# Experts' weights in a ring of their own: one stage of a two-block transformer kernel recounted

### What does this kernel compute?

```python
def moe_ffn(h, w_router, router_bias, w_up, w_down):
    ...                       # each token picks 2 of 16 experts
    padded = (counts + MOE_BLOCK - 1) // MOE_BLOCK * MOE_BLOCK     # MOE_BLOCK = 128
    ...
    blk_e = jnp.minimum(jnp.searchsorted(pad_end, jnp.arange(n_blocks) * MOE_BLOCK, side='right'), N_EXPERTS - 1)
    xs = jnp.concatenate([xt, jnp.zeros((1, D), xt.dtype)], axis=0)[slot_tok]
    xs = xs.reshape(n_blocks, MOE_BLOCK, D)

    def expert_block(args):
        xb, e = args
        gate, up = jnp.split(jnp.matmul(xb, w_up[e]), 2, axis=-1)      # 1024 -> 2 x 512
        return jnp.matmul(jax.nn.silu(gate) * up, w_down[e])           # 512 -> 1024

    ys = lax.map(expert_block, (xs, blk_e)).reshape(n_slots, D)
    out = jnp.zeros((T + 1, D), h.dtype).at[slot_tok].add(ys * slot_w[:, None].astype(ys.dtype))
```

### What does the change do?

The expert stage gets its own ring of `ES` = 12 slabs, `ERING`, in the part of `arena` that holds `MT` and `YG` after the stage, and its own semaphores (`e_full`, `e_used`, `e_mfull`, `e_afull`, `e_mout`, `e_aout`), whose counts begin at zero. Tiles and slabs of the stage are taken out of the program's counts, and `count_skipped` goes. POOL gathers five blocks and then two per round. In the loop it copies the list of row numbers to a fixed place (`XIDX`) first. SP loads three slabs for the stages behind (`pp` and what follows) into the old ring between block 3's slabs and the loop. PE waits for all earlier readers of banks 0 to 7 once before the stage, and for the four last readers once behind it. Matmuls, transposes, copies and their order are as they were.

```diff
+ES = 12
+        LAST = 3
-        def count_skipped(eng, rounds, counts):
-            with eng.Fori(rounds, MORE_ROUNDS) as i:
-                for s, each, base in counts:
-                    eng.wait_ge(s, i * each + base)
-                    eng.sem_inc(s, each)
+        ERING = arena[:, _o["MT"]:_o["MT"] + ES * SLAB * P]
+        XIDX = arena[:, MISC + 95 + 3 * NB:MISC + 97 + 3 * NB].bitcast(I32)
...
-            def loads(b, e, part_, at, i=None):
-                for j in range(8 if part_ == "up" else 4):
-                    row = e * 12 + (m0 + j + (0 if part_ == "up" else 8))
-                    load(m0 + at + j, row, i, 24)
+            def loads(e, slab0, n, row0, i=None):
+                for j in range(n):
+                    slab = slab0 + j
+                    if slab >= ES:
+                        sp.wait_ge(e_used, lin(i, 24, slab - ES + 1))
+                    row = e * 12 + (m0 + row0 + j)
+                    sp.dma_start(ERING[:, (slab % ES) * SLAB * P:(slab % ES + 1) * SLAB * P],
+                                 w_stream[bass.ds(row, 1)].rearrange("o p n -> p (o n)"))\
+                        .then_inc(e_full[slab % ES], 16)
...
             for b in (1, 2, 3):
-                loads(b, expert(b), "up", 12 * b - 4)
-                loads(b - 1, expert(b - 1), "down", 12 * b + 4)
+                loads(expert(b), up_slab(b), 8, 0)
+                loads(expert(b - 1), down_slab(b - 1), 4, 8)
+            back = -12 * EXPERTS
+            for slab in range(m0, m0 + NS - 1):
+                load(slab, slab - back)
...
-            count_skipped(sp, rounds, [(slab_full[n], 6 * 16, 16 * ((before - n + NS - 1) // NS)) for n in range(NS)])
-            loads(NB - 1, expert(3, rounds, 3), "down", 12 * NB - 4)
-            run(SLAB0["pp"], NSLABS, 12 * (NB - EXPERTS))
+            loads(expert(LAST, rounds, LAST), down_slab(LAST, True), 4, 8, rounds)
+            run(m0 + NS - 1, NSLABS, back)
...
-            def wide(t, lhs, i=None):
-                m_read(pe, t - 4, i, 8)
+            def wide(t, lhs, slab0, i=None):
+                if t >= 4:
+                    em_read(pe, t - 4, i)
                 for k, w_ in enumerate(lhs):
-                    w = weights(4, i, 24)
-                    mm = pe.matmul(mbank(t)[:, :], w_, w, start=(k == 0), stop=(k == len(lhs) - 1))
-                    signal(mm, m_full if k == len(lhs) - 1 else None)
+                    slab = slab0 + k // 2
+                    if k % 2 == 0:
+                        pe.wait_ge(e_full[slab % ES], lin(i, 32, 16 * (slab // ES + 1)))
+                    at = (slab % ES) * SLAB * P + (k % 2) * S
+                    mm = pe.matmul(bank[t % 4][:, :], w_, ERING[:, at:at + S], start=(k == 0), stop=(k == len(lhs) - 1))
+                    if k % 2 == 0 and slab > 0:
+                        mm.then_inc(e_used, 1)
+                mm.then_inc(e_mfull, 1)
...
-            count_skipped(pe, rounds, [(m_full, 8, T0["moe"] + 14), (a_full, 8, A0["moe"] + 18),
-                                       (slab_used, 24, SLAB0["moe"] + 43)])
-            act_transposes(NB - 1)
-            down(NB - 1)
+            act_transposes(LAST, rounds)
+            down(LAST, rounds, True)
+            for n in range(4):
+                em_read(pe, down_tile(LAST, True) - 2 + n, rounds)
...
-            for b in range(NB - 1):
+            def gather(b, i=None):
                 if b >= 2:
-                    a_ready(pool, xt_tile(b - 2) + 2)
-                    pool.wait_ge(xg_loaded[b % 2], 16 * (b // 2))
+                    ea_ready(pool, xt_tile(b - 2) + 2, i)
+                    pool.wait_ge(xg_loaded[b % 2], lin(i, 16, 16 * (b // 2)))
+                index = IDX[:, b:b + 1]
+                if i is not None:
+                    index = XIDX[:, b % 2:b % 2 + 1]
+                    pool.tensor_copy(index, IDX[:, bass.ds(i * 2 + b, 1)]).then_inc(x_index, 1)
+                    pool.wait_ge(x_index, i * 2 + (b - 4))
...
+            for b in range(5):
+                gather(b)
+            rounds = rounds_to_run(pool)
+            with pool.Fori(0, rounds) as i:
+                gather(5, i)
+                gather(6, i)
```

More of the change, by code:

```diff
@@ L819, in block_of_slots @@
                 down(b - 1, i)
+            for m in range(4, C8):
+                m_read(pe, T0["pg"] + m)
+            for n in range(5, C8):
+                a_read(pe, A0["xtok1"] + n)
+            a_read(pe, A0["count"])
             x_transposes(0)
@@ L1349, in _ @@
                 finish(4, i)
[L1350 to L1354 removed]
+            finish(LAST, rounds, True)
             norm_act("ln2")
@@ L2535, in _stream @@
     b += ffn(1)
-    rows = NSLABS - 12 * (NB - EXPERTS)
+    rows = NSLABS + 12 * EXPERTS
     assert len(b) == rows * SLAB, (len(b), rows * SLAB)
```

130 lines of the change are left out of this document (69 added, 61 removed).

### Where does the old version spend its time?

The page is one execution under the profiler, slowest core; times in us unless marked ns, Lnnn a source line. Parts: engine busy times, 40 slices in busy tenths (PEclk is TensorE's granted clock), DMA queues, the critical chain, the costliest instruction groups (busy, mean ns, idle before and its releaser), DMA issues.

```text
span 2862.8 us, 28558 instructions
## 1 busy us (share of the span) xinstructions
PE 2678.7 (94%) x9438; PEld 1695.0 (59%) x9438; DVE 1182.0 (41%) x2142; ACT 549.6 (19%) x1164; POOL 100.3 (4%) x122
## 2 busy tenths in 40 slices
PE   7998999997898887699999999999999889999998
PEld 3444444483333333488864688875854446888757
DVE  2046663241011001664637566651240474666413
ACT  2034001030000000221322222210121341222101
POOL 0000000001000001000002000000000110000000
PEclk9999999998999999799999999999999999999999
DMA  3223221234888777122211222222422002222223
GB/s 119 73 70 141 77 73 66 74 118 139 269 286 267 268 274 259 67 89 89 84 56 45 92 78 88 88 85 84 146 67 73 30 0 96 88 87 84 86 96 125
DMA packets 90544, 321.79 MB, mean 112 GB/s; under 512 B 10016, under 2 KB 12080, under 8 KB 90448
## 3 DMA queue, kind: packets, MB, share of 16 engines
q1 hardware_dynamic: 80096, 283.26, 29.2%
q0 software_dynamic: 5216, 17.53, 2.0%
q10 hardware_dynamic: 5152, 19.92, 1.8%
HBM read 298.57 MB, written 22.04 MB: 112 GB/s over the span
## 4 chain that ended last, share of the span: by engine, by line
PE 54%; DVE 4%; ACT 1%; DMA 1%; issue 1%; DVEq 0%; POOL 0%; ACTq 0%; SPq 0%; POOLq 0%
PE bank L909 26%; PE bank L516 16%; PE bank L963 2%; PE bank L1090 2%; PE bank L888 2%; ACT R L1180 1%; PE bank L972 1%; PE bank L611 1%; DVE stat L1583 1%; DVE R L1598 1%; PE bank L1021 1%; PE bank L559 1%; DMA ring<-w_stream 0%; PE bank L857 0%; DVE bank L1577 0%
## 5 line engine op out<-in xcount | busy, mean ns | idle before, releaser
L516 PE MATMUL bank<-arena,ring 128*128 128x256 f32 (+2 forms) x1856 | 571.0, 467 | 5.3 <-DMA ring<-w_stream 2.7
L516 PEld LDWEIGHTS bank<-arena,ring 128*128 128x128 f32 x1856 | 352.4, 190 | 218.7 <-issue 187.4
L516 PE MATMUL bank<-X,ring 128*128 128x512 f32 x944 | 413.2, 596 | 6.9 <-ACT X L1125 5.8
L782 PE MATMUL bank<-ring,arena 128*128 128x512 f32 x768 | 360.7, 616 | 55.3 <-DMA ring<-w_stream 54.0
L909 PE MATMUL bank<-SQ,arena 128*128 128x256 f32 x1488 | 341.4, 379 | 0.0
L516 PEld LDWEIGHTS bank<-X,ring 128*128 128x128 f32 x944 | 180.1, 191 | 233.9 <-issue 232.3
L909 PEld LDWEIGHTS bank<-SQ,arena 128*128 128x128 f32 x1488 | 282.7, 190 | 38.5
L782 PEld LDWEIGHTS bank<-ring,arena 128*128 128x128 f32 x768 | 142.1, 194 | 261.5 <-issue 141.5
L909 PE MATMUL bank<-X,ring 128*128 128x256 f32 x992 | 234.9, 379 | 0.0
L909 PEld LDWEIGHTS bank<-X,ring 128*128 128x128 f32 x992 | 188.4, 190 | 26.4 <-issue 0.9
L909 PE MATMUL bank<-SQ,ring 128*128 128x256 f32 x496 | 117.3, 379 | 0.9 <-DVE R L2150 0.9
(11 more groups left out here) (321 smaller groups left out, 2539.1 us busy)
## 6 DMA issues: line engine op xcount, KB each, us to landing
ring<-w_stream SPq DMA_DIRECT2D x528, 512.0 KB, 3.4
y_slots<-X ACTq DMA_DIRECT2D x1, 9216.0 KB, 26.3
y_slots<-arena ACTq DMA_DIRECT2D x16, 512.0 KB, 5.0
X<-x_t SPq DMA_DIRECT2D x2, 1024.0 KB, 8.3
x_tok<-arena ACTq DMA_DIRECT2D x1, 2048.0 KB, 7.6
out_t<-X SPq DMA_DIRECT2D x16, 128.0 KB, 2.2
part<-params SPq DMA_DIRECT2D x1, 824.0 KB, 10.7
cstt<-constants SPq DMA_DIRECT2D x1, 562.5 KB, 3.7
```

The costliest lines, as they stand in the source:

```text
L516: mm = pe.matmul(mbank(t)[:, 0:width], w, r, start=(k == 0), stop=(k == len(rhs) - 1))
L782: mm = pe.matmul(mbank(t)[:, :], w_, w, start=(k == 0), stop=(k == len(lhs) - 1))
```

### How fast was the old version?

| | us |
|---|---|
| median of 3 runs | 2864.6 (2863.49 to 2872.22) |
| the profiled execution | 2864.66 |
| its span in the trace | 2862.8 |
| PE busy | 2678.7 (94%) |
| VectorE / ScalarE / GpSimd busy | 1182.0 / 549.6 / 100.3 |
| expert stage, first transposition to last result copied | 684.30 to 1129.81 |

### What was predicted before the run?

PE waits for slabs asked for too late, while the DMA engines are not full. From 2864.7 us: -87.7 (stage), -3.4 (end), +2 (start), +1.5 (remainder) gives 2777 us, range 2768 to 2803.

### Did it help?

Faster: a run takes 2.9% less time than it did.

| | before | after |
|---|---|---|
| median of four runs, us | 2864.22 (2863.49 to 2872.22) | 2782.96 (2781.46 to 2787.84) |
| ratio, 95% interval | | 0.9713 [0.9692, 0.9734] |
| profiled execution / its span, us | 2864.66 / 2862.8 | 2781.97 / 2780.1 |
| one block of the expert stage, us | 26.87 | 21.91 |
| DMA rate in the stage, GB/s | 273 | 340 |

The change takes 2.9% off, 81 us. The forecast was 2777 us with a range from 2768 to 2803; the median lies in the range, 6 us above the point.

What follows compares the result with a forecast made beforehand.

Steps and rivals of the forecast that it cites:

- the 184 waits of SP: SP waited 324.9 us for PE to free ring places; read as the DMA queue running dry again and again.
- The stage's term: Expert stage with the ring of twelve: PE becomes the bound, blocks of 21.95 us instead of 26.87; -87.7 us.
- The remainder of 1.5 us: Expert stage blocks: slab signals coming together with a gather or result may still cost PE; +1.5 us, 0 to 8.
- The tail's term: Behind the stage: without gathers for missing blocks, last result and first gather back land sooner; -3.4 us, 0 to -7.
- The start's term: Ahead of the stage: twelve slabs at once beside the scatter of slot numbers cost +2 us, bounds 0 and 5.
- DMA becomes the bound: Rival, expert stage: DMA engines cannot hold the 323 GB/s needed; 2785 to 2822 us, chance 0.17.
- The lower figure of 341: Expert stage: GB/s if the DMA engines were full and a packet took as long as now; lower ceiling estimate.
- The comparison of packets in the text: Against the DMA rival: at 407 GB/s a packet takes less engine time, 1.03 / 407 being 0.84 of 0.82 / 273.
- the low end: Range's lower end for the whole kernel, 2768 us: end -7, start 0, no remainder, 3 for rounding.
- The ring is not deeper in effect: Rival, expert stage: SP's order still holds loads until PE asks, blocks stay at 26.87; about 2850 us, chance 0.05.
- Gathers starve: Rival, expert stage: deep slab queue holds gathers back, x_transposes waits; 2906 us at a 60 us landing, chance 0.04.
- The sign to look for that I had named: Start of the stage: first x_transposes after 690 us would show that the scatter starves.

Runs made afterwards that it cites:

- the kernel that holds until the gather: The changed kernel, but SP holds slabs 3 to 11 of the first twelve until the first gather has landed: 2773.82 us; second time 2776.07 us.
- three slabs under way: The changed kernel, but SP loads each of the first slabs 3 to 11 only once the slab three before it has landed: 2783.56 us.

### Why was the prediction right, and where it was not?

**The bound was read rightly.** PE stood still because slabs were asked for too late, not because the DMA engines were full. A ring that holds four slabs brings the 26.4 us of a block back, one that holds six has 22.07. The block worked out from PE's rows, 21.95 us, is 21.91. One reading on the way was weaker than it sounds: the 184 waits of SP reach from before the stage to its end, and from 740 to 1090 us there are 151 of 1.6 us in the mean and 5.0 at most, against a landing of 3.2 to 7.0 us. They do not show that the queue behind the DMA engines ran dry. What was concluded from it, that slabs are asked for too late, the kernels with four and six slabs show.

**The stage's term** was -87.7 and measured -86.0. up(0,1) and the 15 blocks behind it, up to the last act_transposes, took 335.55 us where the sum had 6.88 + 329.25 = 336.1; behind them it had 9.7, and 12.05 passed. ACT's copy took 2.50 us from the transposes to the last down instead of 1.94, because of the sending ahead of it in ACT's order. The last down and DVE's copy took 9.55 instead of 7.78; there the granted clock was 0.86 from 1040 to 1052 us, behind a wait of 1.89 us, so a part of that stretch at the lower of the two levels. In the second profile of the kernel that holds until the gather, behind the same wait, the clock stayed at 1.00 and the last down took 7.13. Of the eleven profiles with this wait six have 8.8 and five 7.1 to 7.3, so the wait alone does not explain these 1.7 us, and the cause is open. The remainder of 1.5 us for signals within the blocks did not come; 2.3 us came at this other place.

**The tail's term** was -3.4 between 0 and -7, and measured -5.4: -3.8 up to the layer norm, the passage that the term spoke of, and the rest mostly in fourteen matmuls at the upper clock. So its size was nearly right there. The cause that was named is supported by putting two gathers back, which cost 2.2 us at the layer norm; that the rest of the 3.8 is due to the other four is not shown. Six gathers ran beside the last down and the result's way out, not seven, and nine of the 25 ask for blocks that do not exist, of which eight went. One statement held for the kernel before alone: that the chain leaves the stage by the result and the gathers, "not by `pp`". The result is now known 4.0 us behind the copy, the issue included, a gain of 4.6 us, and then `pp` is what lasts longer.

**The start's term is the step that failed**: +2 with bounds 0 and 5, measured +12.2. Another +0.9 came in the first block's `wide`, where the granted clock was 0.71 over the stretch from 691 to 705 us. That this comes from PE's longer idle time is not shown: up(0,0) took 9.40 us behind 28.06 us of idle time, but 8.72 behind 26.12 (three slabs under way) and 9.86 behind 16.74 (the second profile with slabs held until the gather). Two things in that step were wrong. It let the slabs run at the kernel's first rate, 407 GB/s, and be gone by 675; they ran at 63 to 344 in stretches of 3 us and were there until about 685. And it took gathers of 512 KB beside loads as the nearest row for scatters of single numbers, which is near by engine and queue but not by size of element. Eight scatters make the slabs slow and the slabs make the scatters slow; both ends of my range had left the slabs' own rate alone. By the turns of which the Trainium skill (DMA: Bandwidth & Descriptors, Queues, rings and completion order) tells, a late scatter was to wait for one slab's packet, an estimated 1.3 us; the trace shows 8.1 us more in the scatters' wait, so turns alone do not give the time here, though they fit the gathers.

**Why the total was still close.** Against the forecast the start came out 11.0 us dearer, the first block's clock included, the stage 0.2 (with the remainder of 1.5), the tail 2.0 cheaper, 1.65 of it by the clock; and the profiled execution of after was 4.7 us early ahead of all that. Had the kernel's first part ended when it did before, this execution would have missed by 9.6 us instead of 5.0. That the total came so near is in part luck.

**The rivals.** *DMA becomes the bound*: no; the ceiling is 411 GB/s, 27% above the 323 that it was to fall below. The lower figure of 341, from share and rate within the stage, was a poor bound: the share rose from 0.83 to 0.93 while the rate rose by a quarter. The comparison of packets in the text took the share of one row with the rate of the other: of the earlier trace rows, 0.83 goes with 273 GB/s and 0.82 with 287, so the 0.84 is 0.83 or 0.89. Two sums are off by a little without effect: 213 x 0.524 is 111.6 MB, and the low end adds up to 2767 us. *The ring is not deeper in effect*: no; blocks of 21.91. *Gathers starve*: no; 7.4 us, even behind slabs that take 11.7. The sign to look for that I had named, the first x_transposes after 690 us, did come: 691.80, and with it the idle time that a gather ended.

### What carries over to other kernels?

A deeper prefetch is worth what the consumer's rows say, and it was right to read the block from PE's own records; but look at what the first burst of the deep ring lies beside, and hold it until small transfers on the critical path have landed. Here that wait of SP was worth 12 us at the start and cost the stage nothing: the first slabs were there when PE wanted them. When one wait behind a stage shrinks, ask what runs beside it and would last longer; here it was `pp`. A bound for an operation that the trace does not show should come from a row of the same element size, not only of the same engine and queue.

### What was not expected of the hardware?

- Transfers of single 4-byte numbers to scattered places of DRAM, beside slab loads of 512 KB, bring the total rate down from 331 to 63 GB/s with the engines' share at 0.88 and above. Eight scatters and one table read did so with three slabs under way as with twelve. Why the fall comes only some 7 us into the overlap, after 331 GB/s, stays open; it was not tried with scatters of other sizes.
- One core's DMA engines held 411 GB/s over 220 us, with loads of 512 KB, row gathers and stores mixed. A slab then took 11.7 us to land; at 340 GB/s it took 5.4.
- The same matmuls at the same place run at a granted clock of 1.00 in one profile and below it in another: the last down took 7.13 us at 1.00 and 8.83 at 0.81 behind the same wait of 1.89 us, and the layer norm's fourteen matmuls 6.25 us at 1.00 in eight of thirteen profiles and 7.85 to 9.29 at 0.67 to 0.79 in the others. Such a stretch should be taken out before a passage is read.
- A share of 0.93 left room for 21% more: 411 against 340 GB/s. The share of packets' time is no measure of how far the ceiling is.
